# Where the weight sums of a Strassen product are added: in SBUF beside the products, or in DRAM ahead of them

## The chip, the cores and the metric

One core of one Trainium2 chip. The metric is the device time of one execution in microseconds (us). The kernel before was run three times: 1976.73, 1980.1 and 1983.31 us, median 1980.1. All engine times below come from one profiled execution of it.

## What is computed

A backbone of two layers over 512 latent tokens and 256 context tokens of width 1024. Layer 0 is a gated MLP mixer, layer 1 is retention in both directions with four heads; a squared-ReLU MLP follows each. All weights are float32, and each sublayer ends in a LayerNorm of a scaled residual. The change lies in layer 1 and at its entry:

```python
for i in range(DEPTH):                       # DEPTH = 2; i = 1 is the retention layer
    ...
    h_l = x * (1.0 + s1) + sh1
    y_l, y_c = _retention_mixer(h_l, ctx * (1.0 + s1c) + sh1c, ...)
    x = _layernorm(DN_ALPHA * x + g1 * y_l, ln1_g[i], ln1_b[i])
    x = _layernorm(DN_ALPHA * x + g2 * _sq_relu_mlp(...), ln2_g[i], ln2_b[i])

p_l = h_l @ w_in                             # per head: q, k (256 wide), v, g_f, g_b (512 wide)
y = _headnorm(o_f) * silu(g_f) + _headnorm(o_b) * silu(g_b)
return y @ w_out
```

The gates g_f and g_b of one head are one product of 512 tokens x 1024 with 1024 x 1024. The kernel computes it by Strassen's scheme with seven products instead of eight, of sums of blocks of h and sums of blocks of the weights.

## The kernel before, in words

Every float32 operand is split into a high part (rounded to the format that TensorE takes at full rate) and the remainder, and a product is three matmuls. A weight matrix comes in units of 128 x 1024 floats (512 KB). SyncE loads a unit into one of four slots of `raw`, ScalarE copies its high part (`split_hi`, L1788), VectorE subtracts it for the low part (`split_lo`, L2307), and TensorE multiplies. The semaphore `lo_done` counts finished splits; SyncE waits on it before it loads a slot again.

The work is a list of phases. Those of interest are `ffn0z` and `ln0b` (the end of layer 0), then `heads` (heads 0 to 2) and `headz` (head 3). A head does on TensorE: q and k (units 0 to 3), v for six token tiles (units 4 to 7), the scores s0 to s5, the gate products 1, 6, 5 and 3, the forward sums of0 to of3, the gate products 7, 2 and 4, the backward sums ob3 to ob0 with transposes of y, and the down projection (units OUT to OUT+3). Gate products use units GATE to GATE+13, two to a product, in `gates` (L1559 to L1584, first matmul L1578).

Weight sums (T). Of the seven products, 1, 3 and 2 use a plain block of weights (B11, B22, B21); 6, 5, 7 and 4 use sums: T1 = B12+B11, T2 = T1+B22, T3 = B12+B22, T4 = T2+B21. In `head_loads` (L1008), SyncE loads B12 as a base into the slot of `raw` (`base`, L1016), and GpSimd then adds the other blocks to it by adding DMAs, 512 KB each and one after the other (`gate_sum`, L3474, DMA at L3485): 14 such DMAs per head, 56 in all. ScalarE waits for the last one with `head_sum_in` (L1783).

Operand sums (S). The sums S1 to S4 of blocks of h are made once, in head 0, by VectorE and ScalarE (L3159 to L3183), and stored to DRAM (`sum_out`, L1020, 1 MB each). They are fetched for their products: S2 and S1 into s_y and s_gs at the start of the later heads, S4 and then S3 into the one tile s_q (`sum_in`, L1024; S3 at L1057, after product 3 has ended). In head 0, ScalarE may not write forward parts (L2202) before the four stores have landed.

SyncE's queue in a head is a fixed order: the loads of units 4 to 7, S2 and S1, then the gate units with their waits, S4, S3, the units of the down projection and the first units of the next head. It waits in order, so whatever stands behind a waiting instruction waits too.

Residual. At the end of layer 0, GpSimd multiplies the normalised residual of four tiles by the LayerNorm's gain and adds its shift (`ln`, L3388, 16 operations of 128 x 512). VectorE and ScalarE wait for that in head 0 (L3161, L2169), since the memory of gain and shift is used again.

Of the kernel before, what the change touches and what calls it, by code (L numbers as in the profile page):

```python
# [309 lines left out]
def build(nc, w_units, mod0_units, mod1_units, xT_d, x_d, ctx_d, cols_d, cvec_d, wsT_d, bs_d, bv_d, ln_d, decay_d, dist_d, rope_d,  # L310
          small_d, out_d):
    keep = ExitStack()
    with keep:
# [219 lines left out]
        rows_d = nc.dram_tensor("gate_rows_d", (4, 2, D), F32).ap()  # L533
        sums_d = nc.dram_tensor("sums_d", (4, P, 2, UNIT), F32).ap()
# [9 lines left out]
        def unit_in(phase, i, k):  # L544
# [5 lines left out]
            if ORDER.index(phase) > ORDER.index("headz"):  # L550
                value += 16 * HEADS * (HEAD_LOADS.count(u % RAW) - 20 // RAW)
# [14 lines left out]
        HEAD_SUMS = {GATE + 2 * n + j: {6: 2, 5: 1, 7: 1, 4: 3}[q] for n, (q, _, _) in enumerate(GATES) if q in (6, 5, 7, 4) for j in range(2)}  # L566
        HEAD_LOADS = [-1 if n in HEAD_SUMS else slot for n, slot in enumerate(HEAD_SLOTS)]

        BASES0, SUMS0 = [PIECES_F - 1, PIECES_F - 1, PIECES_F - 1, 0], PIECES_F - 1
        SUMS_HEAD = [sum(x for n, x in HEAD_SUMS.items() if HEAD_SLOTS[n] == slot) for slot in range(RAW)]  # L570

        def head_unit_in(h, k):

            n = k % N_HEAD
            slot = HEAD_SLOTS[n]
            value = 16 * (BASE["heads"]["units"] // RAW + HEAD_LOADS[:n + 1].count(slot))
            value += 16 * HEAD_LOADS.count(slot) * (k // N_HEAD)
            if slot == 1:
                value -= 16 * (PIECES_F - 1)
            return slot, h * (16 * HEAD_LOADS.count(slot)) + value  # L580

        def head_sum_in(h, k):

            slot = HEAD_SLOTS[k]
            value = SUMS0 + sum(x for n, x in HEAD_SUMS.items() if n <= k and HEAD_SLOTS[n] == slot)
            return t_sum0[slot], h * (16 * SUMS_HEAD[slot]) + 16 * value

# [55 lines left out]
        GATE_UNITS = {"B11": (12, 13), "B21": (14, 15), "B12": (8, 9), "B22": (10, 11)}  # L643
# [88 lines left out]
        BASE_MUL = {"ln0a": 0, "ln0b": TILES0, "ln1a": TILES0 + 2 * LAT, "ln1b": TILES0 + 4 * LAT}  # L732
# [55 lines left out]
        def _(sp):  # L788
# [219 lines left out]
            def head_loads(h):  # L1008
# [17 lines left out]

                for n in range(RAW):
                    plain(4 + n, n, n)
                if h:
# [13 lines left out]
                for n in range(2):  # L1043
                    base(GATE_UNITS["B12"][n], GATE + n, n)
# [3 lines left out]
                for n in range(2):  # L1048
                    plain(GATE_UNITS["B22"][n], GATE + 2 + n, 2 + n)
                for n in range(2):  # L1050
                    base(GATE_UNITS["B12"][n], GATE + 4 + n, n)
                for n in range(2):
                    base(GATE_UNITS["B12"][n], GATE + 6 + n, 2 + n)
                for n in range(2):
# [2594 lines left out]
```

## Time and profile before

| | us |
|---|---|
| three runs | 1976.73, 1980.1, 1983.31 |
| median | 1980.1 |
| profiled execution, its own time | 1981.35 |
| its span, first to last instruction | 1979.5 |
| TensorE's matmuls busy | 1938.2 (98%) |
| VectorE | 1373.1 (69%) |
| ScalarE | 673.7 (34%) |
| GpSimd | 437.3 (22%) |

The mean granted clock of TensorE is 0.994 of full speed. In the profile, PE is TensorE's matmuls, PEld its weight loads, DVE VectorE, ACT ScalarE, POOL GpSimd and SP SyncE; L12 is line 12 of the kernel. An idle time in square brackets is that of the engine just before the instruction, with what ended it. The profiled execution took 1.85 us more than its span.

### The profile page before, as it was taken

The numbers are of one execution on the slowest core, as the hardware profiler recorded it, in microseconds if no ns is written. First come the engines' busy times: TensorE is split into PE (matmuls) and PEld (weight loads), VectorE is DVE, ScalarE is ACT, GpSimd is POOL, SyncE is SP. The second block draws the span as 40 slices with busy tenths as digits, with TensorE's granted clock in tenths as the row PEclk, the third lists the DMA queues.
The fourth block names the chain that finished last, engine by engine and source line by source line (L and its number), as shares of the span: only waits on it lengthen the run. The fifth ranks groups of instructions, "written<-read, shape, count | busy, mean of one in ns | idle before, by whom it ended". The sixth has DMA issues, their size and how long they took to land.

```text
span 1979.5 us, 24839 instructions
## 1 busy us (share of the span) xinstructions
PE 1938.2 (98%) x9429; PEld 1654.7 (84%) x9429; DVE 1373.1 (69%) x1968; ACT 673.7 (34%) x930; POOL 437.3 (22%) x416
## 2 busy tenths in 40 slices
PE   9999999999999999999998999899999999999998
PEld 7889889889888998898886788688788778888887
DVE  4756678688778776677785744745664577776778
ACT  3413222235322322233543224314323344444443
POOL 0300311322221122221541211121120126210004
PEclk9999999999999999999999999999999999999999
DMA  9623334336998899987259348636826935887656
GB/s 339 241 64 75 116 119 138 95 99 169 213 235 216 214 227 227 246 225 200 85 166 261 92 143 204 166 133 156 216 76 172 246 98 171 223 220 192 175 147 149
DMA packets 124947, 343.78 MB, mean 174 GB/s; under 512 B 17824, under 2 KB 30752, under 8 KB 122400
## 3 DMA queue, kind: packets, MB, share of 16 engines
q1 hardware_dynamic: 90544, 250.80, 37.8%
q0 software_dynamic: 32464, 87.57, 25.0%
q10 hardware_dynamic: 1824, 3.85, 0.5%
q8 instruction: 75, 1.23, 0.3%
q14 instruction: 40, 0.33, 0.1%
HBM read 291.30 MB, written 6.32 MB: 150 GB/s over the span
## 4 chain that ended last, share of the span: by engine, by line
PE 80%; DMA 8%; DVE 6%; issue 2%; ACT 2%; POOL 1%; SPq 0%; DVEq 0%; POOLq 0%; ACTq 0%
PE bank L1130 16%; PE bank L1132 15%; PE bank L1131 15%; DMA raw<-w_units_d 7%; PE bank L1168 4%; PE bank L1170 4%; PE bank L1169 4%; PE bank L1531 3%; PE bank L1533 3%; PE bank L1534 3%; PE bank L1762 2%; PE bank L1760 2%; PE bank L1763 2%; PE bank L1438 1%; DVE w_lo L2307 1%
## 5 line engine op out<-in xcount | busy, mean ns | idle before, releaser
L2307 DVE TENSOR_TENSOR w_lo<-raw,w_hi 128x1024 fp32r<-128x1024 f32 x132 | 171.4, 1298 | 211.5 <-ACT w_hi L1788 211.4
L1788 ACT ACTIVATE w_hi<-raw 128x1024 fp32r<-128x1024 f32 x132 | 139.3, 1055 | 315.7 <-PE bank L1132 158.5
L1130 PE MATMUL bank<-w_hi,act_hi 128*128 128x512 f32 x504 | 198.2, 393 | 0.0
L1132 PE MATMUL bank<-w_hi,act_lo 128*128 128x512 f32 x504 | 196.5, 390 | 0.0
L1131 PE MATMUL bank<-w_lo,act_hi 128*128 128x512 f32 x504 | 196.3, 389 | 0.0
L1130 PE MATMUL bank<-hT_hi,w_hi 128*128 128x384 f32 (+2 forms) x544 | 192.2, 353 | 0.0
L1131 PE MATMUL bank<-hT_lo,w_hi 128*128 128x384 f32 (+2 forms) x544 | 190.8, 351 | 0.0
L1132 PE MATMUL bank<-hT_hi,w_lo 128*128 128x384 f32 (+2 forms) x544 | 190.8, 351 | 0.0
L1168 PE MATMUL bank<-w_hi,hT_hi 128*128 128x512 f32 x336 | 131.1, 390 | 1.8 <-DVE w_lo L2307 1.8
L1169 PE MATMUL bank<-w_lo,hT_hi 128*128 128x512 f32 x336 | 130.8, 389 | 0.0
L1170 PE MATMUL bank<-w_hi,hT_lo 128*128 128x512 f32 x336 | 130.8, 389 | 0.0
L3361 POOL TENSOR_TENSOR res_lat<-res_lat,gy 128x512 f32<-128x512 f32 x56 | 78.6, 1436 | 207.7 <-DVE gy L2416 207.5
L3485 POOL DMA_DIRECT2D raw<-w_units_d x56 | 49.0, 900 | 340.6 <-DMA raw<-w_units_d 340.6
L1130 PEld LDWEIGHTS bank<-w_hi,act_hi 128*128 128x128 f32 x504 | 94.6, 188 | 24.3 <-issue 5.4
L1132 PEld LDWEIGHTS bank<-w_hi,act_lo 128*128 128x128 f32 x504 | 94.6, 188 | 20.0
L1131 PEld LDWEIGHTS bank<-w_lo,act_hi 128*128 128x128 f32 x504 | 94.7, 188 | 19.0
L1130 PEld LDWEIGHTS bank<-hT_hi,w_hi 128*128 128x128 f32 x544 | 102.4, 188 | 9.0 <-issue 0.2
L1131 PEld LDWEIGHTS bank<-hT_lo,w_hi 128*128 128x128 f32 x544 | 102.4, 188 | 8.9 <-issue 0.2
L1132 PEld LDWEIGHTS bank<-hT_hi,w_lo 128*128 128x128 f32 x544 | 102.3, 188 | 8.4
L1831 ACT ACTIVATE w_hi<-raw 128x1024 fp32r<-128x1024 f32 x46 | 48.6, 1056 | 134.1 <-PE bank L1132 116.6
L1796 ACT ACTIVATE act_hi<-stage 128x384 fp32r<-128x384 f32 x96 | 50.4, 526 | 115.0 <-DVE stage L2500 60.6
L3351 POOL TENSOR_TENSOR rstd<-veps,tiny 128x1 f32<-128x1 f32 x58 | 36.7, 647 | 209.5 <-DVE veps L2360 209.5
(447 smaller groups left out, 4936.7 us busy)
## 6 DMA issues: line engine op xcount, KB each, us to landing
raw<-w_units_d SPq DMA_DIRECT2D x266, 512.0 KB, 4.6
raw<-w_units_d POOLq DMA_DIRECT2D x56, 512.0 KB, 7.8
mod<-mod_units_d SPq DMA_DIRECT2D x64, 384.0 KB, 4.5
wsum<-w_units_d SPq DMA_DIRECT2D x45, 512.0 KB, 4.6
wsum<-w_units_d POOLq DMA_DIRECT2D x26, 512.0 KB, 8.1
wsum<-wsum POOLq DMA_DIRECT2D x19, 512.0 KB, 7.1
bv<-mod_units_d SPq DMA_DIRECT2D x16, 512.0 KB, 3.6
s_q<-sums_d SPq DMA_DIRECT2D x8, 1024.0 KB, 9.2
```

Of the source, the lines that this page charges most:

```text
L1130: nc.tensor.matmul(out, s_hi, m_hi, start=first, stop=False)
L1131: nc.tensor.matmul(out, s_hi, m_lo, start=False, stop=False)
L1132: return nc.tensor.matmul(out, s_lo, m_hi, start=False, stop=last)
L1168: nc.tensor.matmul(bank[t][:, :], hT_hi[:, kc, tt], hi[:, c], start=kc == 0, stop=False)
L1169: nc.tensor.matmul(bank[t][:, :], hT_hi[:, kc, tt], lo[:, c], start=False, stop=False)
L1170: last = nc.tensor.matmul(bank[t][:, :], hT_lo[:, kc, tt], hi[:, c], start=False, stop=kc == KC - 1)
L1531: nc.tensor.matmul(out, hi[:, w], x_hi[:, kc, :], start=opens and kc == 0, stop=False, skip_group_check=True)
L1533: nc.tensor.matmul(out, hi[:, w], x_lo[:, kc, :], start=False, stop=False, skip_group_check=True)
L1534: last = nc.tensor.matmul(out, lo[:, w], x_hi[:, kc, :], start=False, stop=kc == KC // 2 - 1, skip_group_check=True)
L1788: nc.scalar.activation(halves_of(phase, k, i)[0], raw[:, s, :], ACT.Copy).then_inc(hi_done, 1)
L2307: tt(lo, raw[:, s, :], f32(hi), ALU.subtract).then_inc(lo_done, 1)
L3361: gt(r, r, gy[:, e % 2, :], ALU.add).then_inc(res_added, 1)
```

## The change

The four weight sums of each head are made in a DRAM tensor, one MB each. SyncE copies a base block there (DRAM to DRAM, no wait), GpSimd adds the other block or the earlier sum with one adding DMA per sum (four per head instead of 14), and all fourteen gate units are then loaded plainly into `raw`, those of a sum after its semaphore. The slots of the gate and output units now simply rotate. In SyncE's order, the bases T1 and T2 come first in a head, T3 and T4 after units 4 to 7; in head 0 the stores of S1 to S4 stand behind gate units 2 and 3; unit 16 stands before the fetch of S3.

The residual's gain is multiplied by VectorE in head 0, a tile at a time, and its shift is added by adding DMAs, as it was already done at `ln0a`. In head 0, one operand sum is moved behind the split of unit 6. In the last head, the splits of the last output units and of the next phase's first unit are moved behind y.

The core of the diff:

```diff
+        weight_sums_d = nc.dram_tensor("weight_sums_d", (HEADS, 4, 2, P, UNIT), F32).ap()
...
-        HEAD_SLOTS = [0, 1, 2, 3] * 2 + [0, 1, 2, 3, 0, 1, 2, 3, 0, 1, 0, 1, 2, 3] + [0, 1, 2, 3]
+        HEAD_SLOTS = [0, 1, 2, 3] * 2 + [n % RAW for n in range(2 * len(GATES) + 4)]
...
-        GATE_UNITS = {"B11": (12, 13), "B21": (14, 15), "B12": (8, 9), "B22": (10, 11)}
+        GATE_UNITS = {"B11": 12, "B21": 14, "B12": 8, "B22": 10}
...
+        GATE_WEIGHT_SUM = {6: T2, 5: T1, 7: T3, 4: T4}
+        GATE_BLOCK = {1: "B11", 3: "B22", 2: "B21"}
...
-                def base(k, n, slot):
-                    sp.wait_ge(lo_done, split + n + 1)
-                    sp.dma_start(raw[:, slot, :], w_units[at + k]).then_inc(t_base0[slot], 16)
+                def base(x, block):
+                    k = at + GATE_UNITS[block]
+                    sp.dma_start(weight_sums_d[h, x], w_units[k:k + 2]).then_inc(t_base0[x], 16)
+
+                def gate_unit(n):
+                    sp.wait_ge(lo_done, split + (GATE + n - 4) + 1)
+                    q = GATES[n // 2][0]
+                    if q in GATE_WEIGHT_SUM:
+                        x = GATE_WEIGHT_SUM[q]
+                        sp.wait_ge(t_sum0[x], 16 * (SUMS0 + h + 1))
+                        unit = weight_sums_d[h, x, n % 2]
+                    else:
+                        unit = w_units[at + GATE_UNITS[GATE_BLOCK[q]] + n % 2]
+                    sp.dma_start(raw[:, n % RAW, :], unit).then_inc(w_in[n % RAW], 16)
...
+                base(T1, "B11")
+                base(T2, "B22")
                 for n in range(RAW):
                     plain(4 + n, n, n)
+                base(T3, "B12")
+                base(T4, "B21")
                 if h:
                     sp.wait_ge(pe_step, step_of(*head_at(h - 1), "y0"))
                     sum_in(S2, s_y)
                     sum_in(S1, s_gs)
-                for n in range(2):
-                    plain(GATE_UNITS["B11"][n], 4 + n, n)
-                base(GATE_UNITS["B12"][0], 6, 2)
+                gate_unit(0)
+                gate_unit(1)
+                gate_unit(2)
                 if not h:
                     sum_out(S1, s_gs)
-                base(GATE_UNITS["B12"][1], 7, 3)
+                gate_unit(3)
                 if not h:
                     sum_out(S3, s_pa[S3])
                     sum_out(S2, s_y)
                     sum_out(S4, s_pa[S4])
-                for n in range(2):
-                    base(GATE_UNITS["B12"][n], GATE + n, n)
+                gate_unit(4)
+                gate_unit(5)
                 sp.wait_ge(s_out, 64)
                 sp.wait_ge(pe_step, step_of(phase, i, f"s{TILES0 - 1}"))
                 sum_in(S4, s_q)
-                for n in range(2):
-                    plain(GATE_UNITS["B22"][n], GATE + 2 + n, 2 + n)
...
-                for n in range(2):
-                    plain(GATE_UNITS["B21"][n], GATE + 8 + n, n)
+                for n in range(6, 14):
+                    gate_unit(n)
+                plain(16, GATE + 10, 2)
                 sp.wait_ge(pe_step, step_of(phase, i, "g3.1"))
                 sum_in(S3, s_q)
+                plain(17, GATE + 11, 3)
+                plain(18, GATE + 12, 0)
+                plain(19, GATE + 13, 1)
                 for n in range(RAW):
-                    plain(16 + n, GATE + 10 + n, n)
-                for n in range(RAW):
-                    plain(20 + n, OUT + n, n)
+                    plain(20 + (n + 2) % RAW, OUT + n, (n + 2) % RAW)
...
-                elif phase in ("heads", "headz") and k in HEAD_SUMS:
-                    act.wait_ge(*head_sum_in(i + (HEADS - 1 if phase == "headz" else 0), k))
...
-                act.wait_ge(res_base, BASE_RES["ln0b"] + LAT)
+                act.wait_ge(shifted0, 16 * (TILES0 + LAT))
...
+            def scale_residual(t):
+
+                tt(res(t), res(t), lnbc0[:, 0, :], ALU.mult).then_inc(res_mul, 1)
...
+                if first:
+                    dve.wait_ge(lnbc_scaled, 2)
+                    dve.wait_ge(stage_lo, before("stage", "heads"))
+                    scale_residual(0)
                 split_lo(phase, i, 4)
...
+                if first:
+                    scale_residual(1)
                 split_lo(phase, i, 5)
+                if first:
+                    scale_residual(2)
+                    scale_residual(3)
                 rotate(1, ("k0", 6), ("k1", 7), DK ** -0.5, 4, 2)
...
-                    dve.wait_ge(res_base, BASE_RES["ln0b"] + LAT)
+                    dve.wait_ge(shifted0, 16 * (TILES0 + LAT))
...
                     operand1_sum(gx22, gx21, gx22)
-                    operand1_sum(gx21, gx11, gx21)
                 split_lo(phase, i, 6)
                 if first:
+                    operand1_sum(gx21, gx11, gx21)
                     operand1_lo(0)
...
-                    if phase == "headz" and t == 3:
-                        split_lo(phase, i, OUT + 2)
-                        split_lo(phase, i, OUT + 3)
-                        split_lo("ffn1a", 0, 0)
+                y_low(0)
                 if phase == "headz":
+                    split_lo(phase, i, OUT + 2)
+                    split_lo(phase, i, OUT + 3)
+                    split_lo("ffn1a", 0, 0)
                     split_lo("ffn1a", 0, 1)
-                y_low(0)
...
-            ln("ln0b", 1, lnbc0, LAT)
-            pool.wait_ge(res_base, BASE_RES["ln1a"])
-            def gate_sum(h, slot, blocks, bases, parts=0, only=None):
+            shift_by_dma0("ln0b", LAT)
+            pool.wait_ge(shifted0, 16 * (TILES0 + LAT))
+            def gate_sum(h, x):
...
+                pool.wait_ge(t_base0[x], 16 * (BASES0[x] + h + 1))
+                if x in (T2, T4):
+                    y = T1 if x == T2 else T2
+                    pool.wait_ge(t_sum0[y], 16 * (SUMS0 + h + 1))
+                    other = weight_sums_d[h, y]
+                else:
+                    k = at + GATE_UNITS["B12" if x == T1 else "B22"]
+                    other = w_units[k:k + 2]
+                nc.gpsimd.dma_start(weight_sums_d[h, x], other, accum_op=ALU.add, max_dma_last_dim=8192)\
+                    .then_inc(t_sum0[x], 16)
...
+                for x in (T1, T2, T3, T4):
+                    gate_sum(h, x)
+                for t in range(LAT):
                     power("heads", h, t, t)
```

## Rows read from the trace of the kernel before

**Rows 1.** The page, busy time and share of the span: TensorE, VectorE.

```profile
PE 1938.2 (98%) x9429; PEld 1654.7 (84%) x9429; DVE 1373.1 (69%) x1968; ACT 673.7 (34%) x930; POOL 437.3 (22%) x416
```

**Rows 2.** Waits of TensorE, whole span: for what, us in total, times, longest.

```profile
PE bank L1578 <- DMA s_q<-sums_d: 17.8, 4, 5.9
PE bank L1578 <- DVE w_lo L2307: 4.1, 5, 1.9
PE bank L1623 <- DVE y L3312: 1.9, 1, 1.9
PE bank L1168 <- DVE w_lo L2307: 1.8, 1, 1.8
PE bank L1578 <- DVE gw_lo L2307: 1.7, 1, 1.7
```

**Rows 3.** Timeline of TensorE, first matmul of product 7, heads 0 to 3.

```profile
1086.94 0.79 PE L1578 MATMUL bank<-w_hi,s_q 128*128 128x512 f32 x1 [5.12 <-DMA s_q<-sums_d]
...
1251.56 0.80 PE L1578 MATMUL bank<-w_hi,s_q 128*128 128x512 f32 x1 [5.85 <-DMA s_q<-sums_d]
...
1412.67 0.50 PE L1578 MATMUL bank<-w_hi,s_q 128*128 128x512 f32 x1 [2.28 <-DMA s_q<-sums_d]
...
1576.84 0.50 PE L1578 MATMUL bank<-w_hi,s_q 128*128 128x512 f32 x1 [4.57 <-DMA s_q<-sums_d]
```

**Rows 4.** Timeline of TensorE, head 0: product 6 begins, the forward sums begin.

```profile
1048.48 0.39 PE L1578 MATMUL bank<-gw_hi,s_y 128*128 128x512 f32 x1
...
1069.42 0.39 PE L1130 MATMUL bank<-v_hi,pa_hi 128*128 128x512 f32 x1
```

**Rows 5.** Windows of 1 us, heads 0 and 3 (busy by engine, granted clock, DMA).

```profile
1086.00:1087.00 1.00, 0.06 (x1) 0.06 (x1) 1.00 (x2) 0.00 (x0) 0.00 (x0) 0.50 1.10 328
...
1092.00:1093.00 1.00, 1.00 (x4) 0.76 (x4) 0.94 (x2) 0.03 (x1) 0.52 (x1) 0.59 1.06 221
...
1577.00:1578.00 1.00, 1.00 (x4) 0.80 (x5) 0.93 (x4) 0.00 (x0) 0.25 (x1) 0.76 1.00 221
...
1580.00:1581.00 1.00, 1.00 (x4) 0.81 (x3) 0.93 (x4) 0.00 (x0) 0.05 (x1) 0.53 1.27 340
```

**Rows 6.** Timeline of SyncE's queue, head 0: loads of B21, then S3.

```profile
1070.40 5.70 SPq L914 DMA_DIRECT2D raw<-w_units_d  x2
1076.14 0.49 SPq L1025 DMA_DIRECT2D s_q<-sums_d  x1
```

**Rows 7.** DMA issues, us to landing: S4 of head 2, S3 of head 1.

```profile
s_q<-sums_d SPq DMA_DIRECT2D x1, 1024.0 KB, 5.1
...
s_q<-sums_d SPq DMA_DIRECT2D x1, 1024.0 KB, 11.6
```

**Rows 8.** Timeline of VectorE, head 0: after product 3.

```profile
1075.66 1.28 DVE L3229 TENSOR_TENSOR gs<-bank,gy 128x512 f32<-128x512 f32 x2
1079.69 1.23 DVE L2307 TENSOR_TENSOR gw_lo<-raw,gw_hi 128x1024 fp32r<-128x1024 f32 x1 [2.75 <-ACT gw_hi L1788]
```

**Rows 9.** Timeline of ScalarE, head 0: after product 3.

```profile
1076.38 1.23 ACT L2194 ACTIVATE gs<-gs 128x512 f32<-128x512 f32 x2 [0.59 <-DVE gs L3229]
1078.60 1.06 ACT L1788 ACTIVATE gw_hi<-raw 128x1024 fp32r<-128x1024 f32 x1 [0.99 <-DMA raw<-w_units_d]
```

**Rows 10.** Timeline of VectorE, start of head 0: a rotation beside GpSimd, the operand sums.

```profile
987.56 1.72 DVE L3132 TENSOR_TENSOR stage<-rbuf 128x512 f32<-128x512 f32 x1
...
1011.35 3.48 DVE L3013 TENSOR_TENSOR gx<-hT_hi,hT_lo 128x1024 f32<-128x1024 f32 x3
1014.86 2.36 DVE L3114 TENSOR_TENSOR gx<-gx 128x1024 f32<-128x1024 f32 x2
```

**Rows 11.** By line, DMA to landing: L3432 (shift), L3485 (weight sums), L1022 (S stores).

```profile
DMA to landing us min/median/max: 4.6/5.9/8.0
...
DMA to landing us min/median/max: 5.2/7.8/12.9
...
DMA to landing us min/median/max: 5.0/8.8/13.2
```

More of the change, by code:

```diff
@@ L575, in head_unit_in @@
             slot = HEAD_SLOTS[n]
-            value = 16 * (BASE["heads"]["units"] // RAW + HEAD_LOADS[:n + 1].count(slot))
-            value += 16 * HEAD_LOADS.count(slot) * (k // N_HEAD)
+            value = 16 * (BASE["heads"]["units"] // RAW + HEAD_SLOTS[:n + 1].count(slot))
+            value += 16 * HEAD_SLOTS.count(slot) * (k // N_HEAD)
             if slot == 1:
                 value -= 16 * (PIECES_F - 1)
[L580 to L586, printed above, removed]
+            return slot, h * (16 * HEAD_SLOTS.count(slot)) + value
         xw0 = [(xw0_hi[:, n, :], xw0_lo[:, n, :]) for n in range(3)]
@@ L3159, in head @@
                 if first:
-                    dve.wait_ge(stage_lo, before("stage", "heads"))
-                    dve.wait_ge(res_base, BASE_RES["ln0b"] + LAT)
+                    dve.wait_ge(shifted0, 16 * (TILES0 + LAT))
                     whole_operand(kcs(gx21[:, :]), first_k, g_second)
@@ L3386, in add_blocks @@
                 power(ln_phase, 0, len(order) - 1, order[-1])
-            def ln(phase, k, lnbc, tiles):
-                pool.wait_ge(lnbc_scaled, k + 1)
-                pool.wait_ge(stage_lo, before("stage", phase) + 2 * KC)
-                for t in range(tiles):
-                    for h in range(2):
-                        c = slice(h * 512, (h + 1) * 512)
-                        gt(res(t)[:, c], res(t)[:, c], lnbc[:, 0, c], ALU.mult).then_inc(res_mul, 1)
-                        pool.wait_ge(res_mul, BASE_MUL[phase] + 2 * t + h + 1)
-                        last = gt(res(t)[:, c], res(t)[:, c], lnbc[:, 1, c], ALU.add)
-                    last.then_inc(res_base, 1)
             def ln_scale(phase, k, lnbc, tiles):
@@ L3426, in weight_sum0, with shift_by_dma0 @@
                 nc.gpsimd.dma_start(out, other, accum_op=ALU.add).then_inc(t_sum0[x], 16)
-            def shift_by_dma0():
-                for t in range(TILES0):
-                    pool.wait_ge(res_mul, BASE_MUL["ln0a"] + t + 1)
+            def shift_by_dma0(phase, tiles):
+                for t in range(tiles):
+                    pool.wait_ge(res_mul, BASE_MUL[phase] + t + 1)
                     nc.gpsimd.dma_start(res(t), lnbc0[:, 1, :], accum_op=ALU.add).then_inc(shifted0, 16)
@@ L3471, in _ @@
             add_blocks("ffn0z", "ln0b", 2 * TILES0)
-            ln("ln0b", 1, lnbc0, LAT)
-            pool.wait_ge(res_base, BASE_RES["ln1a"])
-            def gate_sum(h, slot, blocks, bases, parts=0, only=None):
+            shift_by_dma0("ln0b", LAT)
+            pool.wait_ge(shifted0, 16 * (TILES0 + LAT))
+            def gate_sum(h, x):
                 at = BASE["heads"]["units"] + 20 * h
-                for n, block in enumerate(blocks):
-                    if only is not None and n not in only:
-                        continue
-                    for j in range(2):
-                        if n:
-                            pool.wait_ge(t_sum0[slot + j], 16 * (SUMS0 + SUMS_HEAD[slot + j] * h + parts + n))
-                        else:
-                            pool.wait_ge(t_base0[slot + j], 16 * (BASES0[slot + j] + 2 * h + bases))
-                        nc.gpsimd.dma_start(raw[:, slot + j, :], w_units[at + GATE_UNITS[block][j]], accum_op=ALU.add)\
-                            .then_inc(t_sum0[slot + j], 16)
-            def head_sums(h):
-                gate_sum(h, 2, ["B11", "B22"], 1)
-                gate_sum(h, 0, ["B11"], 1)
-                gate_sum(h, 0, ["B22"], 2)
-                gate_sum(h, 2, ["B11", "B22", "B21"], 2, 2, (0, 1))
-                for t in range(2):
-                    power("heads", h, t, t)
-                gate_sum(h, 2, ["B11", "B22", "B21"], 2, 2, (2,))
-                for t in range(2, LAT):
+                pool.wait_ge(t_base0[x], 16 * (BASES0[x] + h + 1))
[8 more added lines that the diff above has]
+                    .then_inc(t_sum0[x], 16)
+            def head_sums(h):
+                for x in (T1, T2, T3, T4):
+                    gate_sum(h, x)
+                for t in range(LAT):
                     power("heads", h, t, t)
```

21 lines of the change are left out of this document (7 added, 14 removed).

## The prediction

> **What bounds the kernel now.** I read the engines' table first: TensorE is busy 1938.2 us of 1979.5 [rows 1]. Nothing but its 41 idle us, and any time at a low clock, can be won without removing matmuls, and the change removes none. So the second view is TensorE's own waits [rows 2]: 17.8 us, in four waits, belong to the gate products (L1578) and end with the DMA that fills s_q; 4.1, 1.9, 1.8 and 1.7 us end with VectorE. The third is the timeline of those four waits [rows 3]: one per head, in front of the first matmul of product 7, of 5.1, 5.9, 2.3 and 4.6 us. The fourth is the granted clock [rows 5]: after such a wait it reads 0.50 (1.2 GHz of 2.4). In head 0 it stays there from 1086.9 until about 1092.8 (the slice's 0.59 is 82% of low clock), 5.9 us at half speed, 2.9 us lost; in head 3 from 1577.5 to 1580.9, 1.7 us lost. The other two heads show the same, so I count a mean of 2.3 per head, 9 in all. The wait and its clock cost 27 us.
>
> **Why s_q is late.** s_q is first S4 (for product 3), then S3 (for product 7); S3 may be fetched when product 3 has ended. In head 0 that is at T = 1069.4, where the forward sums begin [rows 4]; product 7 could begin 12.4 us later, at 1081.8 (1086.94 less its wait of 5.12). SyncE issues the fetch only at 1076.1, T+6.7 [rows 6]: it stands behind two plain loads (B21 into slots 0 and 1), which wait until the units of product 7 are split, and these wait for a chain of adding DMAs into the same slots. Then it needs 11 us beside more adding DMAs, against 5.1 us for the same megabyte in a quiet moment [rows 7]. Both halves are what the change touches.
>
> **Term 1, S3's fetch.** In the new order SyncE reaches it after loading unit 16, which waits for unit GATE+10 to be split. That split follows product 3: VectorE combines the second tile (1.28 for two, 0.65 each), ScalarE applies two Silus (the second 0.6) and copies the high part 1.06, VectorE subtracts 1.23 [rows 8, 9]. That is 0.65+0.6+1.06+1.23 and some 0.5 for hand-offs: T+4.1, and with the issue of unit 16 the fetch starts at T+4.5 instead of T+6.7. The adding DMAs are over by then, so 5.1 us is nearer than 11; half a megabyte of unit 16 is ahead in the queue, 1.5 to 2 us at the rate of that row. It lands at T+11.1 to T+13, where 12.4 is wanted. I take 0.5 us of waiting per head, 2 in all: -15.8 us, and the clock does not fall: -9. Ends: nothing left (-17.8 and -9), or a fetch of 11 us again, which lands at T+15.5 and leaves 3 us per head and most of the clock's loss. Less traffic in that stretch is why I stand near the first end.
>
> The Trainium skill (DMA: Bandwidth & Descriptors, section "Anatomy of one DMA — SWDGE (gpsimd) path") fits a DMA of GpSimd's queue as 2 us plus the bytes at 436 GB/s, which would make this megabyte an estimated 4.4 us; the trace's quickest took 5.1 [rows 7]. By that rule the 2 us left over would go too, and the sum would be 2 us lower.
>
> **Term 2, the split before product 4.** Four of the five waits of 4.1 us [rows 2] follow from the same lateness: the split of unit GATE+11 waits for its DMA, VectorE's gating and backward decays stand behind it, and product 4's first unit is split after those. With plain loads this ends with product 3, but the chain backward decays, combination, Silu, copy, subtraction stays about 11 us behind the forward sums' end, as long as products 7 and 2 (24 matmuls each in the rhythm of 12.4 us for 54 [rows 4], 11.0 together). I leave 0.4 per head: -2.5 (between -4 and 0).
>
> **Term 3, VectorE at the start of head 0.** GpSimd loses 16 multiplications and additions; VectorE gets four 128x1024 multiplications at 1.18 each (two such cost 2.36 [rows 10]), 4.7 us. In exchange it isn't slowed: a 128x512 operation cost 1.72 beside GpSimd's work [rows 10], where two cost 1.28 later [rows 8]. I count eight slowed operations on this stretch at about 0.9 to 1.1 us each, so VectorE would be where it was, at 1011.4. There it now waits for the shift of the last tile, an adding DMA of a kind that took 4.6 to 8.0 us [rows 11]; issued near 1006.5 it lands at 1011 to 1014.5, median 1012.4. One of two sums (1.18) is moved behind the split of unit 6. So this split ends at 1017.5 to 1020.5 and not 1018.4, and the wait of 1.8 [rows 2] is between 1 and 4: I take +1.2, and +0.4 at unit 7, which is split 8 to 9 us after unit 6 while its matmuls take 8.2. Together +1.6 (0 to +4).
>
> **Term 4, SyncE's queue in head 0.** The new load of GATE+2 waits for the sum T2 in DRAM, and the four stores of S1 to S4 (1 MB each) now stand behind that wait; ScalarE may not write its forward parts, and with them split GATE+2, before all four have landed; the fetch of S4 waits too. T2 is two adds after the last shift (1012 to 1014). No row has an add in DRAM: half a megabyte from DRAM into SBUF takes 5.2 to 12.9, median 7.8 [rows 11]. A whole one takes at least 5.2 and, as two halves in sequence, 15.6; I take 10, since the fixed part is paid once. T2 is then there at 1034. The four stores and two unit loads are 5 MB. Before, the four stores were issued from 1019.5 to 1027.7, the last landing 13.2 us after its issue [rows 11], 21 us for them together with bases and adds; with less beside them I take 15 to 20. ScalarE goes on at 1049 to 1054, product 6's unit is split 3 us later, and product 6, which began at 1048.5 [rows 4], would begin at 1050 if nothing held it. Wait 2 to 7, taken 5, and 2 for the clock by the head 3 rows [rows 5], less the 1.7 of [rows 2] and 1.6 of smaller gaps in products 6, 5 and 3, which go: +4 (between -3, if adds take 5.2, and +15, if they take 15.6).
>
> The Trainium skill (the same page, DMA: Bandwidth & Descriptors, and the same section) says that the wait for the write receipt makes a DMA's end late above all when the target is HBM. No row here shows that for an adding DMA; by that rule this term would be nearer +15.
>
> **Terms at nothing.** In heads 1 to 3 the first two copies are issued at the end of the head before, and T2 is wanted when product 6 is loaded, some 60 us into a head (six v tiles, scores and product 1 lie before it). Copies and adds take four times 10 to 15 there, beside DMA engines that GpSimd and SyncE left mostly idle. If that cover is gone, product 6 waits in every head. The next head's unit 0 is loaded after unit OUT+2 is split, not OUT; it is needed half a down stage (11 us) later and takes 4.6: hidden. At the end of the last head two splits of 2.4 us leave VectorE's queue ahead of y2, which removes the wait of 1.9 [rows 2], but unit OUT+2 is then split after y0, about 1.6 us too late: -0.3.
>
> **Sum.** -15.8 -9 -2.5 +1.6 +4 -0.3 = -22 us. The profiled execution took 1981.35 (span 1979.5 and 1.85 around it), so 1959.4; the median of the runs shown is 1.25 below it: 1958.
>
> **Rivals.**
> **A, as above** (chance 0.68), 1958, own range 1948 to 1970: -17.8 -9 -4 -3 -2 gives 1944 at the best, +15 and +4 in terms 4 and 3 give 1971.
> **B, S3 stays late** (0.15). SyncE must now wait for one split more (GATE+10 rather than GATE+9), and unit 16 is ahead of S3. If the fetch takes 9 us or more, 1 to 3 us of waiting and half of the clock's loss stay in each head: 8 to 16 of term 1 are lost, 1966 to 1974. For it: [rows 7] holds 11.6 for this very fetch. Against: that was beside adds that are gone.
> **C, slower: sums in DRAM are slow** (0.10). In head 0 every us that T2 comes later than 1034 holds SyncE, the four stores, ScalarE and so product 6 by one us. It undoes the gain at T2 = 1056, adds of 21 us; it is slower by over 6 us from adds of 25 us; at 30 us T2 lands at 1074, +40: 1998. Heads 1 to 3 would still hide it. For it: the chain is serial and unseen in this trace. Against: the longest add row is 12.9 for half the bytes, with full queues. The Trainium skill's rule on receipts from HBM (DMA: Bandwidth & Descriptors, the section of term 4) speaks for it.
> **D, no change** (0.07): the waits only move to ScalarE's and VectorE's queues (forward parts, splits), 1974 to 1986. Against: those queues idle in the gate stage mostly for DMAs.
>
> **How the numbers follow.** A measurement of this kernel can tell about 0.3%, 6 us. Faster: A and three quarters of B, 0.79. Same: the rest of B, and D, 0.11. Slower: C, 0.10. The range runs from 1948 to 1977: it leaves out C, the slow half of D and the best ends of A.
>
> **What would show it.** Right: no wait of TensorE on s_q over 1 us and a granted clock of 1.00 through product 7 in all heads; SyncE's fetch of S3 about 4.5 us after product 3; a wait ahead of product 6 in head 0 alone, ended by the stores of S1 to S4; GpSimd without res_lat work at 984 to 1010. Wrong: s_q still listed with over 4 us (B), or a wait of over 15 us in head 0 behind T2 (C), or a wait on units of the v products, which would mean that the copies hold up the plain loads behind them on SyncE's queue.

## The result and the profile after

The kernel after takes 1969.24 us (median of four runs, 1968.84 to 1970.08); the kernel before, on the same chip, 1979.39 us (1976.73 to 1983.31). The ratio is 0.9949, 95% interval 0.9933 to 0.9964: faster by 10 us, where 22 us were forecast. The profiled execution took 1970.08 us, its span is 1968.3. Ratios leave disturbed runs out and are always to runs of the kernel before on the same chip.

TensorE lost 3 us of busy time and 8 us of idle time [rows 1]. The page:

```profile
PE 1935.3 (98%) x9429; PEld 1653.9 (84%) x9429; DVE 1370.1 (70%) x1972; ACT 673.3 (34%) x930; POOL 382.5 (19%) x364
```

TensorE's waits over the whole span (what for, us in total, times, longest), to be laid beside [rows 2]:

```profile
PE bank L1172 <- DVE w_lo L2308: 6.5, 1, 6.5
PE bank L1582 <- issue: 6.0, 1, 6.0
PE bank L1354 <- ACT res_lat L1949: 3.6, 2, 3.3
PE bank L1134 <- DVE gy L2675: 2.4, 1, 2.4
PE bank L1582 <- DVE w_lo L2308: 2.1, 6, 0.5
PE bank L1134 <- DVE xw_lo L2308: 1.4, 2, 1.2
```

The 17.8 us for s_q are gone altogether, and so is the wait for y. But four new or longer waits stand above the rest: unit 6 of head 0 (L1172, 6.5, was 1.8), product 6 of head 0 (L1582, 6.0), and two at the end of the last head (gy, and LayerNorm's tile res_lat). Ten microseconds around the start of product 7, head by head (busy time of PE, PEld, DVE, ACT, POOL; granted clock; DMA share; GB/s):

```profile
1091.00:1101.00 10.00, 10.00 (x46) 8.29 (x45) 6.57 (x12) 3.03 (x5) 0.93 (x1) 1.00 0.00 2
1247.00:1257.00 10.00, 10.00 (x46) 8.28 (x45) 6.51 (x12) 2.86 (x5) 1.17 (x2) 1.00 0.01 2
1403.00:1413.00 10.00, 10.00 (x46) 8.29 (x45) 6.26 (x12) 2.62 (x5) 1.41 (x2) 1.00 0.00 0
1560.00:1570.00 10.00, 10.00 (x45) 8.26 (x45) 6.58 (x12) 3.43 (x6) 0.93 (x1) 1.00 0.00 0
```

The clock is 1.00 in all four; in the kernel before, the ten microseconds from the first matmul of product 7 [rows 3] had 0.71, 0.74, 0.83 and 0.83. Also, the DMA engines are empty here, where [rows 5] has them full. While the fetch of S3 is under way they are not: from its issue to product 7 they are 0.78 busy in head 0 (1.04 before, by the same count).

**Where it went.** The same instruction of TensorE, before and after, at the seams of the stages:

| TensorE reaches | before | after | change | in this stretch | forecast |
|---|---|---|---|---|---|
| forward sums of head 0 [rows 4] | 1069.42 | 1079.66 | +10.2 | +10.2 | +5.6 |
| down projection of head 3 | 1613.29 | 1591.53 | -21.8 | -32.0 | -27.3 |
| end of the span | 1979.5 | 1968.3 | -11.2 | +10.6 | -0.3 |

The two inner seams of the kernel after, and the later one of the kernel before (the earlier is in [rows 4]):

```profile
1079.66 0.39 PE L1134 MATMUL bank<-v_hi,pa_hi 128*128 128x512 f32 x1
...
1591.53 0.47 PE L1134 MATMUL bank<-w_hi,pa_hi 128*128 128x512 f32 x1
```

```profile
1613.29 0.47 PE L1130 MATMUL bank<-w_hi,pa_hi 128*128 128x512 f32 x1
```

So the mechanism aimed at gave more than I forecast: of the 32.0 us, 21.8 are idle time of TensorE and 10.2 its busy time for the same matmuls, 8.9 of these by the clock in the four windows above. Head 0 cost more; and the end of the last head, which I had at nearly nothing, took back a third of the 32 us.

**Head 0.** GpSimd's queue (idle time before an instruction, with what ended it, in brackets):

```profile
993.38 0.91 POOL L3432 DMA_DIRECT2D res_lat<-lnbc  x1 [19.26 <-DVE res_lat L3115]
1003.49 0.87 POOL L3432 DMA_DIRECT2D res_lat<-lnbc  x1 [9.20 <-DVE res_lat L3115]
1005.76 0.86 POOL L3432 DMA_DIRECT2D res_lat<-lnbc  x1 [1.39 <-DVE res_lat L3115]
1012.94 0.86 POOL L3432 DMA_DIRECT2D res_lat<-lnbc  x1 [6.32 <-issue]
1017.81 0.89 POOL L3485 DMA_DIRECT2D weight_sums_d<-w_units_d  x1 [4.01 <-DMA res_lat<-lnbc]
...
1034.54 0.82 POOL L3485 DMA_DIRECT2D weight_sums_d<-weight_sums_d  x1 [6.63 <-DMA weight_sums_d<-weight_sums_d]
```

VectorE's scale of the last tile ended at 1006.5, as forecast, but the DMA that shifts it goes out only at 1012.94; nothing that the profile shows held it. It lands 4.5 us later. VectorE's operand sums wait for it:

```profile
1017.49 1.22 DVE L3014 TENSOR_TENSOR gx<-hT_hi,hT_lo 128x1024 f32<-128x1024 f32 x1 [5.63 <-DMA res_lat<-lnbc]
```

They began at 1011.35 before [rows 10]. Unit 6 starts at 1023.43, not 1018.4, and 4 us at half clock follow (before, the clock was 1.00 behind that wait). Then SyncE's queue and the landing of the four stores (DMA issues, KB each, us to landing):

```profile
1033.95 0.33 SPq L1022 DMA_DIRECT2D raw<-weight_sums_d  x1
1034.32 0.43 SPq L1026 DMA_DIRECT2D sums_d<-s_gs  x1
...
1036.30 0.44 SPq L1026 DMA_DIRECT2D sums_d<-pa_lo  x1
```

```profile
sums_d<-s_gs SPq DMA_DIRECT2D x1, 1024.0 KB, 14.4
sums_d<-pa_hi SPq DMA_DIRECT2D x1, 1024.0 KB, 18.2
sums_d<-s_y SPq DMA_DIRECT2D x1, 1024.0 KB, 20.3
sums_d<-pa_lo SPq DMA_DIRECT2D x1, 1024.0 KB, 22.1
```

The last lands at 1058.4; ScalarE and product 6 (1061.60, idle 6.05) follow it, again with some 4 us of half clock.

**The end of the last head.** VectorE:

```profile
1597.14 0.69 DVE L3303 TENSOR_TENSOR pa_lo<-bank,pa_hi 128x512 fp32r<-128x512 f32 x1 [2.23 <-ACT pa_hi L2246]
1597.75 2.35 DVE L2308 TENSOR_TENSOR xw_lo<-raw,xw_hi 128x1024 fp32r<-128x1024 f32 x2
1603.42 1.22 DVE L2308 TENSOR_TENSOR w_lo<-raw,w_hi 128x1024 fp32r<-128x1024 f32 x1 [3.33 <-ACT w_hi L1790]
1607.61 1.23 DVE L2308 TENSOR_TENSOR in_v_lo<-raw,in_v_hi 128x1024 fp32r<-128x1024 f32 x1 [2.96 <-ACT in_v_hi L1790]
1608.75 0.68 DVE L2675 TENSOR_TENSOR gy<-bank,gate_lat 128x512 f32<-128x512 f32 x1
```

Units OUT+2 and OUT+3 (xw) are split behind the last y_low. Their slots, 0 and 1, are those of ffn1a's units 0 and 1, so SyncE can load those only then:

```profile
1598.99 0.33 SPq L907 DMA_DIRECT2D raw<-w_units_d  x1
1600.12 0.33 SPq L907 DMA_DIRECT2D raw<-w_units_d  x1
```

ScalarE waits 5.22 and 3.12 us for them, VectorE for ScalarE, and VectorE's first drain of the down projection (gy, the operation that empties a bank of TensorE's results), next in its queue, comes 17.2 us behind the projection's start. Before, it came 6.2 us behind:

```profile
1619.53 0.69 DVE L2674 TENSOR_TENSOR gy<-bank,gate_lat 128x512 f32<-128x512 f32 x1
```

TensorE runs out of free banks, then waits for LayerNorm:

```profile
1611.22 0.80 PE L1134 MATMUL bank<-xw_hi,pa_hi 128*128 128x512 f32 x1 [2.37 <-DVE gy L2675]
1620.46 1.09 PE L1354 MATMUL bank<-ident,res_lat 128*128 128x128 f32 x8 [3.28 <-ACT res_lat L1949]
```

### The profile page after: what moved, and what is told of

Read it like the earlier page. It is cut to its first block, busy times and chain, and to the rows that moved or that the text cites. A ratio compares the mean times of both kernels' runs of the same rounds, so it can differ in the third digit from the quotient of the medians.

```text
span 1968.3 us, 24854 instructions
## 1 busy us (share of the span) xinstructions
PE 1935.3 (98%) x9429; PEld 1653.9 (84%) x9429; DVE 1370.1 (70%) x1972; ACT 673.3 (34%) x930; POOL 382.5 (19%) x364
## 3 DMA queue, kind: packets, MB, share of 16 engines
q0 software_dynamic: 27280, 77.08, 21.8%
q8 instruction: 75, 1.23, 0.2%
## 4 chain that ended last, share of the span: by engine, by line
PE 86%; DVE 5%; issue 3%; POOL 2%; ACT 2%; DMA 1%; SPq 1%; POOLq 0%; DVEq 0%; ACTq 0%
PE bank L1134 17%; PE bank L1136 16%; PE bank L1135 16%; PE bank L1172 4%; PE bank L1173 4%; PE bank L1174 4%; PE bank L1535 3%; PE bank L1538 3%; PE bank L1537 3%; PE bank L1766 2%; PE bank L1767 2%; PE bank L1764 2%; PE bank L1582 2%; PE bank L1584 2%; PE bank L1585 2%
## 5 line engine op out<-in xcount | busy, mean ns | idle before, releaser
L2308 DVE TENSOR_TENSOR w_lo<-raw,w_hi 128x1024 fp32r<-128x1024 f32 x132 | 169.0, 1283 | 182.4 <-ACT w_hi L1790 182.1
L1172 PE MATMUL bank<-w_hi,hT_hi 128*128 128x512 f32 x336 | 132.0, 393 | 6.7 <-DVE w_lo L2308 6.5
L2439 DVE TENSOR_TENSOR w_lo<-raw,w_hi 128x1024 fp32r<-128x1024 f32 x46 | 56.2, 1222 | 36.8 <-ACT w_hi L1833 36.8
```

The source lines that it names most:

```text
L1172: nc.tensor.matmul(bank[t][:, :], hT_hi[:, kc, tt], hi[:, c], start=kc == 0, stop=False)
L2308: tt(lo, raw[:, s, :], f32(hi), ALU.subtract).then_inc(lo_done, 1)
```

## Experiments

Twelve kernels in three sets of four, each run four to eleven times. A diff is shortened to the lines that move, and its comments say in which engine's order they stand. The kernel before had medians of 1979.4 to 1981.7 us beside the different sets, so a difference of medians across sets is good to some 2 us; the ratios take this out, but the interval of each is some 2 to 3 us to either side. The rows are those of one profiled execution per kernel; where that one was far from the median, its time is given.

### The end of the last head

Two kernels: the two splits alone back in their old place, and the whole old order of the end.

```diff
 y_low(0)                                   # VectorE, headz
-split_lo(phase, i, OUT + 2)
-split_lo(phase, i, OUT + 3)
 split_lo("ffn1a", 0, 0)
...
 # loop over t = 3 .. 0, behind y_step of tile t
+if phase == "headz" and t == 3:
+    split_lo(phase, i, OUT + 2)
+    split_lo(phase, i, OUT + 3)
```

> The kernel after, with one thing put back: in the last head VectorE splits units OUT+2 and OUT+3 after y_step of tile 3, not behind y_low(0). My theory is that their place behind y_low(0) held back the loads of ffn1a's units 0 and 1 (slots 0 and 1 come free only with these two splits) and, VectorE being in order, the drains of the down blocks: the first drain comes at about 1600.5 instead of 1608.75 us, the waits of PE on xw_lo (1.4) and gy (2.4) go, and some 2 us are lost ahead of the second transposes of y, where the two splits now stand. In all -5 to -8 us against the kernel after: 1961 to 1964. Rival: the turned order of the slots alone makes the load late, wherever the split stands: -2 to 0 us, 1967 to 1969.

Measured: 1961.21 us, ratio 0.9894 (0.9879 to 0.9909). 8.0 us less than the kernel after by the medians, 8.2 by the profiled spans, 11 by the ratios: at the good end of what the theory gave, or beyond it. SyncE's loads of ffn1a's units 0 and 1, then VectorE:

```profile
1586.48 1.65 SPq L907 DMA_DIRECT2D raw<-w_units_d  x2
```

```profile
1585.23 2.35 DVE L2308 TENSOR_TENSOR xw_lo<-raw,xw_hi 128x1024 fp32r<-128x1024 f32 x2
...
1599.86 1.22 DVE L2308 TENSOR_TENSOR w_lo<-raw,w_hi 128x1024 fp32r<-128x1024 f32 x1 [0.26 <-ACT w_hi L1790]
1601.00 1.22 DVE L2308 TENSOR_TENSOR in_v_lo<-raw,in_v_hi 128x1024 fp32r<-128x1024 f32 x1
1602.14 0.68 DVE L2675 TENSOR_TENSOR gy<-bank,gate_lat 128x512 f32<-128x512 f32 x1
```

The drain comes 6.6 us earlier than in the kernel after, the wait on gy is gone, that for res_lat is 0.7, and TensorE's clock from 1610 to 1615 is 1.00 where the kernel after has 0.66. The price is a wait of 1.1 us for y ahead of the second transposes.

The second kernel adds the old places of ffn1a's units:

```diff
 # ScalarE, headz: back ahead of and between the copies of y
+split_hi("ffn1a", 0, 0, used_unit(phase, i, OUT - 1))
 for t in reversed(range(LAT)):
     ...
+    if phase == "headz" and t == 1:
+        split_hi("ffn1a", 0, 1, step_of(phase, i, "ob0"))
 # VectorE: ffn1a unit 0 behind OUT+3 at t == 3, unit 1 ahead of y_low(0)
```

> The kernel after with the whole order of the last head's end as it was before: OUT+2, OUT+3 and ffn1a's unit 0 split after y_step of tile 3, unit 1 ahead of y_low(0), and ScalarE's two halves of them ahead of and between the copies of y. If the place of the instructions is all that cost the 10.6 us, the whole of them comes back: 1958 to 1960. My theory says that it can't, since unit 0 now lies in a slot that is freed two splits later: its load is issued behind the split of OUT+2, ScalarE stands 4 to 5 us ahead of its first copy of y and VectorE ahead of the statistics of tile 2, and PE waits 3 to 6 us for y. Then 1964 to 1968, slower than with the two splits alone moved.

Measured: 1967.72 us, 0.9927 (0.9914 to 0.994). 6.5 us slower than with the two splits alone, as my theory had it. ScalarE, then TensorE, which waits 5.6 us for y in all (this execution took 1970.63 us, the slowest of six):

```profile
1592.41 1.06 ACT L1790 ACTIVATE w_hi<-raw 128x1024 fp32r<-128x1024 f32 x1 [6.51 <-DMA raw<-w_units_d]
```

```profile
1597.40 0.63 PE L1627 MATMUL bank<-ident,y 128*128 128x128 f32 x4 [3.64 <-DVE y L3326]
```

So the old order can't simply be restored: unit 0 lies in a slot that is freed two splits later. What matters is that the two splits come early and that nothing which waits for the late loads stands ahead of y.

### The stores of head 0

```diff
 gate_unit(1)                               # SyncE
-gate_unit(2)
-if not h: sum_out(S1, s_gs)
-gate_unit(3)
 if not h:
+    sum_out(S1, s_gs)
     sum_out(S3, s_pa[S3]); sum_out(S2, s_y); sum_out(S4, s_pa[S4])
+gate_unit(2)
+gate_unit(3)
```

> The kernel after with head 0's four stores of the operand sums ahead of gate unit 2 in SyncE's order, so that none waits behind the wait for the weight sum T2 (1033.95 us): S1's goes out at about 1025.7, S3's at 1026.8, S2's at 1032.8, S4's at 1034. Theory that SyncE's order holds them back: the last lands at 1050 to 1054 instead of 1058.4, PE's wait ahead of product 6 (6.05 us, and some 2 us of half clock behind it) shrinks by 4 us or goes: 1961 to 1965. Rival, that the adding DMAs in DRAM beside them set their landing (14 to 22 us each): the last one still goes out at 1034 and lands at 1055 to 1058: 1967 to 1969.

Measured: 1965.11 us, 0.9911 (0.9896 to 0.9927), with executions from 1961.0 to 1967.7. The wait ahead of product 6 falls from 6.0 to 2.8 us (in an execution of 1967.06). But of the four stores only the first is quick (4.3 us); the others take 12.5, 14.0 and 20.3 beside the adds T3 and T4, and the last lands at 1055.3, a microsecond later than I gave. SyncE's order is a part of the cost; what the rest is, the next kernel shows.

```diff
 for x in (T1, T2, T3, T4):                 # GpSimd
+    if not h and x == T3:
+        pool.wait_ge(s_out, 64)
     gate_sum(h, x)
```

> The kernel after with GpSimd waiting, in head 0 alone, for the four stores before it issues the adds T3 and T4 (needed only for products 7 and 4, at 1092 us and later). If the two adds beside the stores make them slow, the stores land 6 us or more earlier, the wait of 6.05 us ahead of product 6 and its half clock go: 1960 to 1963. If the stores are slow for another reason (T2's wait in SyncE's order, or the stores' own traffic): 1967 to 1969. In either case nothing is lost at products 7 and 4.

Measured: 1963.23 us, 0.9904 (0.9889 to 0.9918). The stores, issued within 1.3 us of where they were:

```profile
sums_d<-s_gs SPq DMA_DIRECT2D x1, 1024.0 KB, 6.5
sums_d<-pa_hi SPq DMA_DIRECT2D x1, 1024.0 KB, 9.2
sums_d<-s_y SPq DMA_DIRECT2D x1, 1024.0 KB, 10.1
sums_d<-pa_lo SPq DMA_DIRECT2D x1, 1024.0 KB, 11.2
```

Half the time for the same four stores, with two adds of 1 MB moved out of their way. No wait is left ahead of product 6. I had said that nothing would be lost later; 2.4 us are, at product 3 (1067.86), whose plain units now travel beside the two adds (12.0 us to landing).

### The residual

First the part undone: GpSimd's 16 operations and the waits on them as before, and the moved operand sum back ahead of the split of unit 6; the DRAM sums kept.

```diff
-scale_residual(0)                          # VectorE
...
-scale_residual(3)
-shift_by_dma0("ln0b", LAT)                 # GpSimd
-pool.wait_ge(shifted0, 16 * (TILES0 + LAT))
+ln("ln0b", 1, lnbc0, LAT)
+pool.wait_ge(res_base, BASE_RES["ln1a"])
```

> The kernel after with the residual's scale and shift given back to GpSimd's 16 operations, as before; the weight sums in DRAM stay. If the residual part is what costs at the start of head 0 (its last adding DMA goes out at 1012.94 us and lands at 1017.4, and PE waits 6.5 us for unit 6 with 2 us of half clock behind it), then unit 6 is waited for 1.8 us again, T1's add goes out at about 1011 instead of 1017.8, the stores land some 5 us earlier and part of the wait ahead of product 6 goes too: 1960 to 1964. Rival, that VectorE's shared port costs as much as it did before and the late stores come from the DRAM adds alone: 1966 to 1969.

Measured: 1962.45 us, 0.9904 (0.9889 to 0.992), 6.8 us less than the kernel after. Unit 6 is waited for 1.9 us, T1's add goes out at 1010.39 and the wait ahead of product 6 is 4.2 us.

Then the part alone, put on the kernel before (the same lines the other way round):

> The kernel before with only the residual part of the change: scale by VectorE, shift by four adding DMAs. By the theory that this part loses: unit 6 is waited for some 6.5 us instead of 1.8, with half clock behind it, and GpSimd's first adds into the gate units start 6 to 7 us later, which the four waits for S3 don't give back: 4 to 9 us slower than the kernel before. Rival, that the faster VectorE (0.69 instead of 1.72 us for one operation) pays for it: within 2 us of the kernel before.

Measured: 1986.51 us, 1.0026 (1.0017 to 1.0035): 5 us slower than the kernel before. Its waits, in the slowest of eleven executions (1991.41 us), so that their sizes are more than the median has:

```profile
PE bank L1578 <- DMA s_q<-sums_d: 21.2, 4, 6.8
PE bank L1168 <- DVE w_lo L2307: 6.5, 1, 6.5
```

The residual part, with its four shift DMAs, is a loss by either route; all of the gain is the weight sums'. Next, VectorE does the shift as well:

```diff
 # VectorE, scale_residual(t); tile 1 moved ahead of the second context key block
 tt(res(t), res(t), lnbc0[:, 0, :], ALU.mult).then_inc(res_mul, 1)
+dve.wait_ge(res_mul, BASE_MUL["ln0b"] + t + 1)
+tt(res(t), res(t), lnbc0[:, 1, :], ALU.add).then_inc(res_base, 1)
 # GpSimd
-shift_by_dma0("ln0b", LAT)
-pool.wait_ge(shifted0, 16 * (TILES0 + LAT))
```

> The kernel after with the shift of the residual done by VectorE too (four more additions of 1.22 us, the second tile's pair in its idle time ahead of the second context key block), no adding DMA for it, and GpSimd free to issue T1's add as soon as the copy has landed, at about 996 us instead of 1017.8. Theory that the four adding DMAs on GpSimd's queue are the cost: VectorE's sums of operands start at 1013.5 to 1014.5 instead of 1017.49, PE waits 3 to 4 us for unit 6, all four DRAM adds are done by about 1030, the stores then land in under 12 us and no wait is left ahead of product 6: 1957 to 1961. Rival, that VectorE is as late with its own additions (they fill what the DMA took): 1966 to 1969.

Measured: 1955.71 us, 0.9871 (0.9856 to 0.9886), 1.3 us better than the range I gave. GpSimd's queue, and TensorE's waits in head 0:

```profile
985.59 0.83 POOL L3485 DMA_DIRECT2D weight_sums_d<-weight_sums_d  x1 [10.60 <-DMA weight_sums_d<-w_units_d]
...
1000.84 0.82 POOL L3485 DMA_DIRECT2D weight_sums_d<-weight_sums_d  x1 [2.03 <-DMA weight_sums_d<-w_units_d]
```

```profile
PE bank L1172 <- DVE w_lo L2308: 2.8, 1, 2.8
```

T2's add goes out at 985.6, not 1026.2 (T1's goes even before, as the first two copies do). All adds are over before the stores, which land in 3.9 to 9.2 us, and the wait ahead of product 6 has no row of its own any more. Done by VectorE alone, the residual part is no loss but a gain: 6.7 us less than with GpSimd's 16 operations, in the same set. Last, only the fourth tile's shift on VectorE:

```diff
 tt(res(t), res(t), lnbc0[:, 0, :], ALU.mult).then_inc(res_mul, 1)
+if t == 3:
+    dve.wait_ge(res_mul, BASE_MUL["ln0b"] + t + 1)
+    tt(res(t), res(t), lnbc0[:, 1, :], ALU.add).then_inc(res_base, 1)
-shift_by_dma0("ln0b", LAT)
+shift_by_dma0("ln0b", 3)
```

> The kernel after with only three of the four shifts as adding DMAs; the fourth tile is shifted by VectorE behind its scale (one more addition of 1.22 us). If the late start of head 0 is the fourth DMA's, which goes out 6.4 us behind its scale (1012.94 against 1006.5 us) for a reason that the profile calls issue, then VectorE's sums of operands start at 1013 to 1014 instead of 1017.49, PE's wait for unit 6 falls from 6.5 to 2 to 3 us, and T1's add goes out at about 1013.5 instead of 1017.8: 1962 to 1965. Rival, that any adding DMA in this stretch lands so late: 1968 to 1970.

Measured: 1965.87 us, 0.9919 (0.9902 to 0.9935), a microsecond above what I gave. At unit 6 the theory holds (wait 2.0 us; VectorE's sums follow its own work without a wait, at 1014.84). But the wait ahead of product 6 grows to 7.6 us in the profiled execution (1969.1 us, the slowest of six): the adds still run beside the stores, which again take 14.4 to 22.2.

The two causes together, residual on GpSimd and T3, T4 behind the stores (both diffs above):

> The kernel after with the residual on GpSimd as before and, in head 0, the adds T3 and T4 behind the four stores. With the residual back alone the stores still took 14 to 22 us and PE still waited 4.2 us ahead of product 6, then with half clock. If both causes stand side by side, the wait and the half clock go here too and up to 2 us come back at product 3: 1956 to 1959. Rival, that the earlier T1 and T2 had already taken what the later T3 and T4 can give: 1961 to 1963.

Measured: 1958.1 us, 0.9878 (0.986 to 0.9895). They stand side by side: no wait is left ahead of product 6, and the longest at the gate products is 1.2 us, at product 3 (2.4 with T3 and T4 late alone).

### Why S3 is in time

```diff
 plain(16, GATE + 10, 2)                    # SyncE
 sp.wait_ge(pe_step, step_of(phase, i, "g3.1"))
-sum_in(S3, s_q)
 plain(17, GATE + 11, 3)
+sum_in(S3, s_q)
```

> The kernel after with the fetch of S3 behind the load of unit 17 in each head's order on SyncE, which issues it 6.4 us behind the first forward sum instead of 4.2 (before: 6.7), with one more load in flight. If the earlier issue alone took away the wait of 2.3 to 5.9 us per head, most of it returns: 3 to 5 us at each of four heads with its half clock, 1981 to 1990. If the DMA engines, free of the 1.5 MB of adds per head, alone took it away: no wait, 1968 to 1970. My theory has both: the fetch lands in 7 us at 13.4 behind the first forward sum, and product 7 starts at 12.3: 0.5 to 1.5 us per head, 1970 to 1976.

Measured: 1968.54 us, 0.9942 (0.9928 to 0.9956): the same as the kernel after. SyncE's queue in head 0, and the landing of all eight fetches into s_q:

```profile
1083.13 2.53 SPq L907 DMA_DIRECT2D raw<-w_units_d  x2
1085.71 0.43 SPq L1029 DMA_DIRECT2D s_q<-sums_d  x1
```

```profile
DMA to landing us min/median/max: 4.8/5.4/6.0
```

The fetch goes out about as late as before [rows 6], with another load ahead of it, and TensorE's longest wait for it in a head is some 0.3 us. My theory (that both the earlier issue and the emptier engines were needed) fell: with the adds gone from the DMA engines, which are 0.70 busy from the fetch's issue to product 7, a fetch issued 6.4 us behind the first forward sum is still in time, if only just.

### The corrections together

The shift on VectorE and the two splits early (diffs above):

> The kernel after with the shift on VectorE and, in the last head, the splits of OUT+2 and OUT+3 behind y_step of tile 3: the two corrections together. They lie 570 us apart, so they should add: 1955.7 less 8.0, 1947 to 1949. If LayerNorm's wait at the end of the last head grows by what is won, 1951 to 1955.

Measured: 1949.14 us, 0.9835 (0.9818 to 0.9853), faster than both kernels: 20 us less than the kernel after. The corrections add, to within 1.5 us (1955.7 less 8.0 is 1947.7). TensorE's waits for unit 6 and for LayerNorm's tile, and its row of the page:

```profile
PE bank L1172 <- DVE w_lo L2308: 2.8, 1, 2.8
...
PE bank L1354 <- ACT res_lat L1949: 1.3, 2, 0.6
```

```profile
PE 1929.2 (99%) x9429; PEld 1650.4 (85%) x9429; DVE 1374.7 (71%) x1976; ACT 673.1 (35%) x930; POOL 378.8 (19%) x360
```

One more turn, ffn1a's splits behind the first drains:

```diff
 drain_block(phase, 0, order)               # VectorE, headz
-split_lo("ffn1a", 0, 2)
 drain_block(phase, 1, order)
+split_lo("ffn1a", 0, 0)                    # 1 and 2 behind second_half(0), second_half(1)
```

> The same two corrections, and VectorE splits ffn1a's units 0, 1 and 2 behind the first drains of the down blocks and the statistics between them, not ahead of them. If the drains' order is what is left of the tail (PE's wait for LayerNorm's tile ahead of the transposes), 1 to 2 us less than the kernel with the two corrections alone, 1945 to 1947; if nothing is left there, the same within 1 us, 1947 to 1949.

Measured: 1950.44 us, 0.9845 (0.9828 to 0.9862), no gain; the splits now stand between the statistics, and the longest wait for LayerNorm's tile is 2.0 us, not 0.6.

## Why the prediction was wrong in its size, point by point

**Term 1 (-15.8 and -9): right, and a little low.** The whole 17.8 us went and the clock stayed at 1.00 in every head. The fetch started at 1083.84, 4.2 us behind the first forward sum (I had 4.5), and landed in at most 7.0 us. But the reason was half wrong: the later issue in the experiment cost nothing. The sum behind the 0.5 us per head was loose, too: 4.5, 5.1 and 1.5 to 2 make T+11.1 to T+11.6, all ahead of the 12.4 wanted, so that no row asked for that wait. The Trainium skill's fit (DMA: Bandwidth & Descriptors, "Anatomy of one DMA — SWDGE (gpsimd) path") is of DMAs on GpSimd's queue, and this fetch is SyncE's, so it does not bear on the term as the prediction had it; the quickest fetch took 4.8 us here, where the estimate by that fit was 4.4.

**Term 2 (-2.5): right, nearly.** The wait ahead of product 4 is now 0.42 to 0.47 us in each head (0.4 forecast); with two short ones beside them, the 4.1 us fell to 2.1, so by 2.0. The -32.0 of the table, where I had -27.3, has 2.0 us more of s_q, 1.9 of the wait for y, which I had netted into the last term, and 1.2 more of busy time (10.2, where I had 9 for the clock), less 0.5 here.

**Term 3 (+1.6, 0 to 4): mis-sized; it measured about +7.** The wait for unit 6 grew by 4.7 us, and 2 us of clock follow, which I left out because the old wait of 1.8 had cost none; the part undone gave 6.8 back. VectorE was free at 1011.85, near the 1011.4 I gave, though my count did not say so: eight operations at 0.9 to 1.1 give back 7 to 9 us, not the 4.7 added. The step that failed is "issued near 1006.5": the scale did end there, the landing time of 4.5 us was even below the range of [rows 11], but the DMA left GpSimd 6.4 us late.

**Term 4 (+4): right in size, by luck, and wrong in its cause.** T2 was there at 1033.95 (1034 forecast), but by two misses that cancel: the first add left at 1017.81, not at 1014 or sooner, and the two adds took 7.9 and 7.7 us, not 10 each. The wait was 6 (5). The +10.2 of head 0, less 7 for term 3 and 0.3 that TensorE was late when head 0 began, leaves 3. But I had the stores land by 1054 "with less beside them": there was more, T3 and T4, and they, more than the place in SyncE's queue, made the stores slow (11.2 us against 22.1 for the last). The Trainium skill's sentence on receipts from HBM (DMA: Bandwidth & Descriptors, "Anatomy of one DMA — SWDGE (gpsimd) path"), by which this term would be nearer +15, did not decide it: +15 needed adds of 15.6 us there. Stores to DRAM took 3.9 to 9.2 us once no add ran beside them.

**The end of the last head (-0.3): this is the step that broke the forecast; it cost 10.6 us.** I weighed the two moved splits by what they do to TensorE (the wait for y gone, 1.6 us late at OUT+2) and both came true: the new wait on xw_lo is 1.2 us. I did not follow the slots that these splits free, nor what stands behind the late units in VectorE's queue. "Needed half a down stage later and takes 4.6: hidden" was worked out for the next head's unit 0. At the last head the same slot belongs to ffn1a's unit 0, whose split stands ahead of the drains of the down projection, and these free TensorE's banks and feed LayerNorm. At least 8.0 of the 10.6 us came back with the two splits alone.

The three misses are +4.6, -4.7 and +10.9; with them -22.0 becomes -11.2, the difference of the two spans. That the first two cancel is luck; what remains is the end of the last head. Of the rivals, B (S3 stays late) and C (slow sums stop head 0) didn't happen. D (the waits only move to the other engines' queues) happened in part, at head 0. No rival had a cost at the end of the last head. Of the terms at nothing, the cover of heads 1 to 3 held: TensorE has no wait at product 6 there.

**Open.** Why the fourth shift DMA waits 6.3 us is not settled. The wait was 6.32 to 6.34 us in the kernel after and in all six experiments where the four stay, and each time the DMA left 0.3 us after the third had landed (here 1005.76 plus 6.9). At `ln0a`, where the shift was already made by such DMAs, the fourth also left 0.2 to 0.3 us after the third had landed, in the kernel before and in the kernel after (489.36 against 481.79 plus 7.3), though its tile had been scaled 1.7 us earlier (the profile puts that wait down to VectorE's next operation). So it goes with the third's landing in every case. A plain limit of two in flight does not fit: the second had landed at 1009.6, 3.3 us before the fourth left. T2's and T3's adds of 1 MB went out 0.5 us apart. What holds the DMA is not shown; no run changed anything but the number of these DMAs.

## What to carry to other kernels

When an instruction that frees a buffer is moved, follow the buffer to its next user and then that user's engine: what stands behind it in the in-order queue is what will be late, and it may belong to another stage. Count moved transfers as traffic at the place where they land, not only at the place they leave: one experiment here halved the time of four stores by issuing two unrelated adds later. And where a change has two parts, measure each alone; here one part won some 19 us, even with the costs that it brought, and the other lost 5 to 7 with its four DMAs, but gained 6.7 without them.

## What the runs showed of the hardware that I had not expected

- An adding DMA of 1 MB from DRAM to DRAM took 7.7 us at the quickest and 19.3 at the slowest (median 13.8) over the four heads of the kernel after. By the Trainium skill's fit for GpSimd's DMAs (DMA: Bandwidth & Descriptors, "Anatomy of one DMA — SWDGE (gpsimd) path") the estimate is 4.4 us; the measurement decides, for adds whose target is DRAM.
- Four 1 MB stores to DRAM took 14.4 to 22.1 us beside such adds and 6.5 to 11.2 without them, issued at almost the same times.
- One tile's shift (128x1024) took VectorE 1.23 us, with GpSimd issuing nothing but DMAs; as an adding DMA of half a megabyte it landed 4.5 to 10.7 us behind its issue. Of such DMAs the fourth also left 6.3 us late, 0.3 us after the third had landed (above, under Open).
